# Prompt attention: score products in two fp32r parts, and one output bank per branch

**Profiler page.** The page is one execution under the profiler, slowest core; times in us unless marked ns, Lnnn a source line. Parts: engine busy times, 40 slices in busy tenths (PEclk is TensorE's granted clock), DMA queues, the critical chain, the costliest instruction groups (busy, mean ns, idle before and its releaser), DMA issues.

```text
span 3207.8 us, 46542 instructions
## 1 busy us (share of the span) xinstructions
PE 3034.9 (95%) x20048; PEld 2809.8 (88%) x20048; DVE 1075.8 (34%) x1475; ACT 588.9 (18%) x932; POOL 1084.0 (34%) x598
## 2 busy tenths in 40 slices
PE   7999889989999769999999999999999999999996
PEld 5999868877777528899999999989898999999996
DVE  5000363345555121332222222334525222322223
ACT  3100014545444120111110000121112000011112
POOL 6432132410000162433333333433444333333331
PEclk9999988989999789999999999999999999999998
DMA  3211322310000352111111111031021111111111
GB/s 126 74 48 60 126 68 79 135 53 1 1 1 1 100 158 85 40 47 47 46 46 46 46 46 46 26 130 43 27 93 46 47 46 46 46 46 46 46 39 53
DMA packets 197871, 184.76 MB, mean 58 GB/s; under 512 B 7301, under 2 KB 181634, under 8 KB 196394
## 3 DMA queue, kind: packets, MB, share of 16 engines
q1 hardware_dynamic: 187498, 149.25, 14.7%
q0 software_dynamic: 10240, 33.56, 3.4%
HBM read 161.88 MB, written 25.09 MB: 58 GB/s over the span
## 4 chain that ended last, share of the span: by engine, by line
PE 80%; issue 7%; DVE 6%; POOL 3%; ACT 2%; DMA 1%; another core or an unknown queue 1%; SPq 0%; POOLq 0%; ACTq 0%; DVEq 0%
PE psum L259 47%; PE psum L390 6%; PE psum L283 5%; PE psum L1295 4%; PE psum L1565 3%; PE psum L1621 3%; PE psum L1599 2%; PE psum L271 1%; POOL whl L229 1%; DVE ntmp L358 1%; PE psum L1955 1%; POOL srows L950 1%; PE psum L1279 1%; PE psum L305 1%
## 5 line engine op out<-in xcount | busy, mean ns | idle before, releaser
L259 PE MATMUL psum<-xhi,whl 128*128 128x344 f32 x4704 | 875.0, 321 | 4.5 <-issue 2.3
L229 POOL TENSOR_TENSOR whl<-wraw,zeroc 128x1024 fp32r<-128x1024 f32 x186 | 353.6, 1901 | 1266.2 <-PE psum L259 872.8
L259 PEld LDWEIGHTS psum<-xhi,whl 128*128 128x128 f32 x4704 | 765.8, 188 | 5.4 <-issue 4.5
L259 PE MATMUL psum<-xlo,whl 128*128 128x344 f32 x2352 | 500.4, 321 | 0.0
L232 POOL TENSOR_TENSOR whl<-wraw,whl 128x1024 fp32r<-128x1024 f32 x186 | 451.8, 2429 | 14.6
L259 PE MATMUL psum<-ahi,whl 128*128 128x344 f32 x2304 | 427.5, 320 | 0.0
L259 PEld LDWEIGHTS psum<-xlo,whl 128*128 128x128 f32 x2352 | 399.3, 189 | 0.0
L259 PEld LDWEIGHTS psum<-ahi,whl 128*128 128x128 f32 x2304 | 373.1, 188 | 3.0 <-DVE hT L450 2.5
L441 DVE CAST ahi<-frel 128x1032 fp32r<-128x1032 f32 x64 | 178.3, 2786 | 520.1 <-ACT frel L434 520.1
L450 DVE TENSOR_TENSOR hT<-hT,psum 128x1032 f32<-128x1032 f32 x128 | 157.3, 1229 | 489.1 <-PE psum L259 426.9
L432 ACT ACTIVATE frel<-psum 128x1032 f32<-128x1032 f32 x64 | 66.1, 1034 | 1206.3 <-PE psum L259 1188.6
(11 more groups left out here) (361 smaller groups left out, 3401.8 us busy)
## 6 DMA issues: line engine op xcount, KB each, us to landing
wraw<-in_w_ffn SPq DMA_DIRECT2D x128, 512.0 KB, 3.8
wraw<-in_w_in_ab SPq DMA_DIRECT2D x26, 512.0 KB, 3.6
h_spill<-hT SPq DMA_DIRECT2D x2, 4128.0 KB, 12.5
hT<-h_spill SPq DMA_DIRECT2D x8, 1032.0 KB, 8.0
wraw<-in_w_in_c SPq DMA_DIRECT2D x16, 512.0 KB, 3.9
xtok<-in_x_prompt SPq DMA_DIRECT2D x2, 2048.0 KB, 13.0
wrow<-in_state_win_kv SPq DMA_DIRECT2D x4, 1024.0 KB, 13.9
wraw<-in_w_out_ab SPq DMA_DIRECT2D x8, 512.0 KB, 4.0
```

The lines of the kernel that those rows point to most:

```text
L229: pool.tensor_tensor(whl[:, s, 0, :], raw, zeroc[:, 0:1].to_broadcast([P, UNIT]), ALU.add).then_inc(w_hi, 1)
L259: last = pe.matmul(psum[:, 3 * bset + c, 0:TC], w, rhs[ah][:, k0 + k, c * TC:(c + 1) * TC], start=(k == 0 and n == 0), stop=(k == kn - 1 a ...
```

**Old kernel.**

| what | before |
|---|---|
| median of 3 runs | 3207.34 us (3193.57 to 3207.39) |
| the profiled execution's own time | 3209.55 us |
| its span | 3207.8 us |
| TensorE matmul busy | 3034.9 us, 95% |
| VectorE busy | 1075.8 us, 34% |
| ScalarE busy | 588.9 us, 18% |
| first and last score product of the prompt attention | 676.9 and 1041.8 us |

**Reference program.**

```python
o_cmp, o_sel = nsa_cmp_sel(q, kv_cmp, kv_sel, jnp.arange(S), pe, w1, w2)
o_win = window_attn_prompt(q, kv_win)                       # WINDOW = 512
# each branch: s = q.k * ATT_SCALE; p = masked_softmax(s, mask); o = p.v
o_b = gates[..., 0:1] * o_cmp + gates[..., 1:2] * o_sel + gates[..., 2:3] * o_win
```

**Patch.** A query head's high part (rounded to fp32r) and low part (the remainder) lie in the upper and lower 64 rows of `qhl`. The doubled keys are held as high part `kh` and low part `kl` instead of `kte` and `kto`, and a score product becomes two fp32r products. The order of jobs becomes all heads of "s", then all of "w". Transposes alternate between two banks, ScalarE copies all of them, and the eight heads of a branch collect in one bank that VectorE weighs and adds in one go. `qhl` lies where the sample part's first gather lands, so that gather waits for the end of attention; the zero fills by GpSimd go away.

```diff
-            body = [("c", i, 0)] + [(x, i, h) for h in range(HB) for x in "sw"]
+            body = [("c", i, 0)] + [(x, i, h) for x in "sw" for h in range(HB)]
...
-                act.activation(kte[0:64, bg, c], psum[0:64, 5 + n % 2, :], ACT.Copy).then_inc(p_kd, 1)
-                act.activation(kto[64:P, bg, c], psum[64:P, 5 + n % 2, :], ACT.Copy).then_inc(p_kd, 1)
+                act.activation(kh[:, bg, c], psum[:, 5 + n % 2, :], ACT.Copy).then_inc(p_kd, 1)
...
+        def dve_keys_low(dve):
+            for n in range(8):
+                bg, half = n // 2, n % 2
+                dve.wait_ge(p_kd, n + 1)
+                c = slice(512 * half, 512 * half + 512)
+                dve.tensor_tensor(kl[:, bg, c], psum[:, 5 + n % 2, :], kh[:, bg, c].bitcast(F32), ALU.subtract)\
+                    .then_inc(p_kl, 1)
+
+        def query_parts(i):
+            parts = []
+            for odd in range(2):
+                r, o = slice(64 * odd, 64 * odd + 64), slice(64 - 64 * odd, 128 - 64 * odd)
+                heads = qhl[:, i % 2, :, :].rearrange("p (j a) t -> p a j t", a=2)[:, odd, :, :]
+                parts.append((qB[r, :, i * P:(i + 1) * P], heads[r, :, :], heads[o, :, :]))
+            return parts
+
+        def act_queries(act, i):
+            if i >= 2:
+                act.wait_ge(p_qk, soft_no[job_no[("w", i - 2, HB - 1)]] + 1)
+            for q, high, low in query_parts(i):
+                act.activation(high, q, ACT.Copy).then_inc(p_qh, 1)
+
+        def dve_queries(dve, i):
+            dve.wait_ge(p_qh, 2 * i + 2)
+            for q, high, low in query_parts(i):
+                dve.tensor_tensor(low, q, high.bitcast(F32), ALU.subtract).then_inc(p_ql, 1)
...
-                    last = pe.matmul(psum[:, bank, 0:w], qB[:, h // 2, qs],
-                                     (kte, kto)[h % 2][:, bg, (lo + b0) * P:(lo + b0) * P + w],
-                                     start=True, stop=True)
+                    pe.matmul(psum[:, bank, 0:w], qhl[:, i % 2, h, :], kh[:, bg, cols], start=True, stop=False)
+                    last = pe.matmul(psum[:, bank, 0:w], qhl[:, i % 2, h, :], kl[:, bg, cols], start=False, stop=True)
...
+                    if u >= 2:
+                        pe.wait_ge(p_ea, u - 1)
...
+                        o = psum[:, 4 + u % 2, (b - b0) * P:(b - b0 + 1) * P]
...
-                        last = pe.matmul(psum[:, bank, 0:64], ptb[:, k % 2, b * P:(b + 1) * P],
+                        last = pe.matmul(psum[:, bank, 64 * h:64 * h + 64], ptb[:, k % 2, b * P:(b + 1) * P],
                                          kvp[:, lo + b, c0:c0 + 64], start=(b == 0), stop=(b == nb - 1))
...
-                w = min(4, blocks(jobs[n])) * P
-                act.activation(ptb[0:m, k % 2, 0:w], psum[0:m, 4, 0:w], ACT.Copy).then_inc(p_ea, 1)
+                for b0 in range(0, blocks(jobs[n]), 4):
+                    u = first_bank[n] + b0 // 4
+                    act.wait_ge(p_T, u + 1)
+                    w = min(4, blocks(jobs[n]) - b0) * P
+                    act.activation(ptb[0:m, k % 2, b0 * P:b0 * P + w], psum[0:m, 4 + u % 2, 0:w], ACT.Copy)\
+                        .then_inc(p_ea, 1)
...
-                dve.tensor_copy(ptb[0:m, k % 2, 512:512 + w], psum[0:m, 5, 0:w]).then_inc(p_ed, 1)
...
-                dve.scalar_tensor_tensor(o, psum[:, 6 + k % 2, 0:64], wgt[:, c:c + 1], o, ALU.mult, ALU.add)\
-                    .then_inc(p_cb, 1)
+                dve.tensor_tensor(out, out, otmp[:, :], ALU.add).then_inc(p_cb, 1)
...
-            pool.memset(kte[64:P, :, :], 0.0).then_inc(p_z, 1)
-            pool.memset(kto[0:64, :, :], 0.0).then_inc(p_z, 1)
...
+                if b == 0:
+                    pool.wait_ge(p_cb, GROUPS)
                 gather(pool, cache_sel[0], srows[:, b % 2, :, :], b, range(NT), s_sr[b % 2])
```

More of the change, by code:

```diff
@@ L1148, in dve_mid @@
             outputs(7)
+            dve_keys_low(dve)
             outputs(8)
@@ L1441, in sp_mid @@
                   state_win[0, :, 1:WIN].rearrange("b t a g d -> b (t a g d)"))
-        kte = at("kte", R_G, [P, 4, SEQ])
-        kto = at("kto", R_W + 16384, [P, 4, SEQ])
+        kh = at("kh", R_G, [P, 4, SEQ], F32R)
+        kl = at("kl", R_W + 16384, [P, 4, SEQ], F32R)
         kvp = at("kvp", R_G + 16384, [P, NT, 512])
@@ L1448, in build @@
         ptb = at("ptb", R_G + 40960, [P, 2, SEQ])
+        qhl = at("qhl", R_W, [P, 2, HB, P], F32R)
         ob = at("ob", R_H + 20480, [P, 2, 512])
@@ L1452, in build @@
         nmax = at("nmax", R_H + 26752, [P, 4])
-        psm = at("psm", R_H + 26784, [P, 4])
-        wgt = at("wgt", R_H + 26816, [P, 4])
+        psm = at("psm", R_H + 26784, [P, 2, HB])
+        wgt = at("wgt", R_H + 26848, [P, 2, HB])
+        otmp = at("otmp", R_H + 26912, [P, 512])
         jobs = []
         for i in range(NT):
-            body = [("c", i, 0)] + [(x, i, h) for h in range(HB) for x in "sw"]
+            body = [("c", i, 0)] + [(x, i, h) for x in "sw" for h in range(HB)]
             if i:
@@ L1464, in build @@
         soft_no = {n: k for k, n in enumerate(SOFT)}
-        work_no = {n: k for k, n in enumerate(WORK)}
+        job_no = {j: n for n, j in enumerate(jobs) if j}
+        GROUPS = 3 * NT
         def blocks(j):
@@ L1471, in blocks, with banks, banks_done, group @@
             return i + 1 if kind == "s" else min(i, 4) + 1
[L1473 to L1477, removed]
+        def banks(n):
+            return (blocks(jobs[n]) + 3) // 4
+        first_bank = {n: sum(banks(x) for x in WORK if x < n) for n in WORK}
+        def banks_done(n):
+            return first_bank[n] + banks(n)
+        def group(j):
+            return 3 * j[1] + "csw".index(j[0])
         p_kv = sem("kv_landed")
@@ L1481, in build @@
         p_kT = sem("keys_transposed")
-        p_kd = sem("keys_ready")
-        p_z = sem("key_zeros")
+        p_kd = sem("keys_high")
+        p_kl = sem("keys_low")
+        p_qh = sem("queries_high")
+        p_ql = sem("queries_low")
         p_qk = sem("scores")
@@ L1488, in build @@
         p_T = sem("probs_transposed")
-        p_ea = sem("probs_evacuated_act")
-        p_ed = sem("probs_evacuated_dve")
+        p_ea = sem("probs_evacuated")
         p_pv = sem("values_product")
         p_cb = sem("output_combined")
-        p_wt = sem("branch_weight")
         p_tl = sem("output_low_half")
@@ L1500, in pe_keys @@
             if n >= 2:
-                pe.wait_ge(p_kd, 2 * (n - 1))
+                pe.wait_ge(p_kl, n - 1)
             for q in range(4):
@@ L1522, in dve_keys @@
                         .then_inc(p_dup, 1)
+        def dve_keys_low(dve):
[21 more added lines that the diff above has]
+                dve.tensor_tensor(low, q, high.bitcast(F32), ALU.subtract).then_inc(p_ql, 1)
         def pe_nsa(pe):
             pe.wait_ge(m_oe, 2)
-            pe.wait_ge(p_kd, 16)
-            pe.wait_ge(p_z, 2)
+            pe.wait_ge(p_kl, 8)
             pe.wait_ge(m_cm, 2)
@@ L1539, in scores @@
                         pe.wait_ge(p_p, k - 1)
[L1540 to L1544, removed]
                 if kind == "c":
@@ L1550, in scores @@
                     for h in range(HB):
-                        r, q = qh(h)
+                        r = slice(64 * (h % 2), 64 * (h % 2) + 64)
                         c0 = (h // 2) * NCMP_P
-                        last = pe.matmul(psum[:, B + h % 2, c0:c0 + NCMP_P], q, kcTp[r, h // 4, :],
-                                         start=False, stop=True, skip_group_check=True)
+                        last = pe.matmul(psum[:, B + h % 2, c0:c0 + NCMP_P], qB[r, h // 2, i * P:i * P + P],
+                                         kcTp[r, h // 4, :], start=False, stop=True, skip_group_check=True)
                     last.then_inc(p_qk, 1)
                     return
+                if kind == "s" and h == 0:
+                    pe.wait_ge(p_ql, 2 * i + 2)
                 lo = 0 if kind == "s" else max(0, i - 4)
@@ L1561, in scores @@
                     w = min(4, nb - b0) * P
-                    diag = b0 + 4 >= nb
+                    diag_ = b0 + 4 >= nb
                     edge = kind == "w" and i >= 4 and b0 == 0
                     bank = B + b0 // 4
-                    last = pe.matmul(psum[:, bank, 0:w], qB[:, h // 2, qs],
-                                     (kte, kto)[h % 2][:, bg, (lo + b0) * P:(lo + b0) * P + w],
-                                     start=True, stop=True)
+                    cols = slice((lo + b0) * P, (lo + b0) * P + w)
+                    pe.matmul(psum[:, bank, 0:w], qhl[:, i % 2, h, :], kh[:, bg, cols], start=True, stop=False)
+                    last = pe.matmul(psum[:, bank, 0:w], qhl[:, i % 2, h, :], kl[:, bg, cols], start=False, stop=True)
                     if edge:
@@ L1570, in scores @@
                                          skip_group_check=True)
-                    if diag:
+                    if diag_:
                         c0 = (nb - 1 - b0) * P
@@ L1578, in transposes @@
```

(125 more changed lines are left out.)

**Effect.** Change in run time: -0.54%.

| | before | after |
|---|---|---|
| median | 3206.71 us (13 runs) | 3191.58 us (13 runs, 3184.2 to 3198.36) |
| ratio, 95% interval | 1 | 0.9946 [0.9937, 0.9956] |
| attention, first exponential of the compressed branch to the first gather behind | 678.66 to 1048.71 = 370.1 us | 678.39 to 1027.71 = 349.3 us |

A forecast was written before the change was run, and what follows sets the result against it. TensorE was taken to bound attention from its middle on, and the rest of the program to follow on it. Savings of 35 + 12 + 5 less 5 of new waits gave 47 us less: 3160 us, between 3138 and 3180.

The forecast's parts named there:

- 512-column products, 35 us: Prompt attention: 176 two-pass score products 0.43 us apart become single fp32r products of about 0.23 us, saving 35 us.
- Narrower products, 12 us: Prompt attention: the 208 narrower passes save only some 12 us, as loading weights does not shrink.
- New waits, 5 us: Prompt attention: ScalarE's and VectorE's work per wide job fits beside TensorE's nearly 4 us; 5 us of new waits charged.
- The way in which the prediction saw it end slower: ScalarE's in-order queue exposes 1.22 and 1.11 us in each of 64 wide jobs: 149 us, about 3309 us; chance slower 0.03.
- Banks, key preparation, fewer VectorE operations, 5 us: Alternating transpose banks remove a few us of early waits, key preparation saves 2 or 3; VectorE isn't the limit; 5 us.
- The gather behind attention: The sample part's gather, now waiting for attention's end, has other sample work to hide behind; no cost charged.

**Why the prediction was wrong: the products gained, the clock and ScalarE's queue took half of it.**

The main cause of the measured 15 us is the fp32r products: with them replaced by float32 products and everything else of the change kept, the kernel took 3208.03 us, as the kernel before (ratio 1.0006), against 3191.58. The forecast added up 35 us for the 512-column products, 12 for the narrower ones and 5 for the rest, less 5 for new waits: 47. Three steps of it failed. The narrower products gave about 5 us, not 12. The sum had no term for TensorE's clock, and tiles 0 and 1 got 7 us longer at half clock. And the waits of TensorE behind ScalarE's queue took about 10 us that one edit brought back, not 5. With one edit against each of the two losses (32 redundant products added in tiles 0 and 1; ScalarE's copies ahead of its exponential in tiles 4 to 7) the kernel took 3171.71 us, 35 us below the 3206.71 before.

| attention, us by profile | tiles 0, 1 | tiles 2, 3 | tiles 4 to 7 | sum |
|---|---|---|---|---|
| before | 56.2 | 79.3 | 234.6 | 370.1 |
| the change with float32 products | 56.1 | 76.8 | 234.7 | 367.5 |
| the change | 63.4 | 71.7 | 214.3 | 349.3 |
| the change with these two edits | 57.4 | 71.6 | 203.3 | 332.3 |

- **512-column products, 35 us: right at the source.** A pass took 0.43 us, an fp32r product 0.23. In the middle of tile 7, from one job's mask to the next, a selected job fell from 4.44 us (float32 products, rest as changed) to 3.67, that is 0.19 us for each of four; 176 x 0.19 = 33 us.
- **Narrower products, 12 us: mis-sized.** A window job in the middle of its tile holds two products of 512 and two of 128 columns and fell from 2.92 to 2.51 us: the two wide ones account for all of it. In tile 2, with 384 columns, a job of two fell by about 0.16 us, so 0.08 each; in tile 6 a selected job, two of 512 and two of 384, fell from 3.89 to 3.22 us, which leaves 0.14 for each of the narrower two. All 48 of 384 columns so give about 5 us. For the 256 columns of tile 1 nothing is shown, as the clock differs there. About 38 us were to be had, not 47.
- **The clock: missing from the sum.** The prediction read the granted clock, 1.00, in the middle of attention only. In tiles 0 and 1 TensorE was granted 0.70 and 1.00 with float32 products and 0.50 and 0.69 with fp32r products, of its two levels of 1.2 and 2.4 GHz, and the tiles took 63.4 us, not 56.1: the change lost 7 us where it should have gained some. That the products did it is shown by adding some: with 32 more, whose results are overwritten, the clock was 0.77 and 1.00 and the tiles took 57.4 us, although TensorE's idle time in them did not fall (5.3 us without, 6.6 us with them). The Trainium skill, "TensorE: Matmul & The Clock Gate", Part 1, has the default state throttled and activity release it; the trace agrees, 50 us at half clock without the added work and 13 with it. The granted clock of the whole program says the same beyond these single traces: it was 0.957 to 0.966, 0.962 on average, in 13 executions of the changed kernel, 0.966 to 0.971 in ten with float32 products and 0.967 to 0.971 in four with the 32 added, 0.968 on average in both. By what property the fp32r products hold the clock down stays open: by the profile TensorE was busy for 26.77 of 29.42 us of tile 0 with them, and for 23.03 of 27.15 us with float32 products.
- **New waits, 5 us: too small.** The prediction compared ScalarE's total per job with TensorE's and found that it fits. That is true of the jobs in the middle of a tile, but not at a change of tile or branch, where steps differ in length. In tile 7 two copies whose transposes had ended at 983.8 us started at 985.3, behind an exponential that had waited for VectorE's maximum until 984.2, and TensorE waited 1.24 us for the bank. The Trainium skill, "TensorE: Matmul & The Clock Gate", Part 1 ("Engine queue depths"), calls ScalarE and VectorE strict first in, first out; these rows agree. Going over to fp32r products brought tiles 2 to 7 from 311.5 to 285.9 us, 25.6 of the 38 there were; putting the copies first in tiles 4 to 7 returned 11.0 us. About 1 us of these is a short spell at half clock in tile 4 (0.96): in the kernel that has float32 products in tiles 0 and 1 alone, tiles 4 to 7 took 213.25 us at 1.00.
- **The way in which the prediction saw it end slower, ScalarE's queue exposing 149 us, was right in kind and far off in size.** It put the wait at each of the 64 wide jobs; it shows at a few jobs of a tile.
- **Banks, key preparation, fewer VectorE operations, 5 us: no net effect**, as the kernel with float32 products and the rest of the change shows (3208.03 us; its attention is 2.5 us shorter than before). The key preparation saved nothing on the path, since the first tile's query parts took its place: the first score product starts at 676.9 us in both. VectorE's 50 us less were not on the path.
- **The gather behind attention: right, as far as shown.** GpSimd's 16 gathers ran from 1027.7 to 1048.1 us, and the first values were taken at 1088.6 us. From the end of attention to the output projection it was 194.3 us before and 196.7 after; in the profiled executions of all eight kernels here this part took 193.7 to 202.4 us, so 2.4 us are no sign of a loss. Of the 20.8 us by which attention became shorter, the spans of the two profiled executions differ by 17.7.

Left open, beside the property that holds the clock down: why float32 products in tiles 0 and 1 alone brought the clock only to 0.56 and 0.93 there (60.2 us), where the same products in all tiles had 0.70 and 1.00, and what makes the part behind attention vary. Nor was it run whether the copies first would shorten the kernel with float32 products too; there the same job of tile 7 that takes 5.09 us in the changed kernel takes 5.11 against 4.44 for the next ones, so not all of the 10 us need be new.

**What to carry to other kernels.**

Where other engines run only just hidden behind TensorE, a shorter product saves until the next engine's latency shows; look at the irregular steps (first jobs of a tile, switch of branch), not at the sum per steady job. In an in-order queue put the work that is ready ahead of the work that waits, and see where that costs. Putting the copies first gave 11.0 us in the wide tiles 4 to 7 and cost 4.6 us in the narrow tiles 2 and 3. Read the granted clock stage by stage: here shorter products in a stretch of small jobs came with a lower clock there, and the stretch took 63.4 us, not 56.1.

**What the runs showed of the hardware that I had not expected.**

- 32 products of 512 columns whose results were overwritten made two tiles 6.0 us shorter (63.4 to 57.4): the granted clock rose from 0.50 and 0.69 to 0.77 and 1.00.
- The same instructions in tiles 0 and 1 took 60.2 us at granted clocks of 0.56 and 0.93 and 56.1 us at 0.70 and 1.00, in two kernels that differ only behind them.
- At 128 columns the two fp32r products were no faster than the two float32 passes: a window job became 0.41 us shorter, as much as its two 512-column products give.
